# Four more merge units ahead, a first gather with its own product, and six early pieces of the first expert

**Profiler page.** How to read it: one execution, slowest core, us unless ns; L and a number is a source line. 1 busy time by engine, 2 the same in 40 slices (tenths; PEclk the granted TensorE clock), 3 DMA queues, 4 the chain that set the end, 5 groups by cost and what they waited for, 6 DMA issues and landing times. The chain is left out here.

```text
span 2706.1 us, 41174 instructions
## 1 busy us (share of the span) xinstructions
PE 2590.4 (96%) x13541; PEld 2152.0 (80%) x13542; DVE 1637.3 (61%) x2208; ACT 1494.2 (55%) x2641; POOL 610.8 (23%) x706
## 2 busy tenths in 40 slices
PE   7999999899999999999799999579999999999997
PEld 6788777678888888888699999458788888888886
DVE  4401555388777777776534333578766677866673
ACT  4312776477766766666312221358666677766663
POOL 0000111045444444443000000022221222221221
PEclk9999999999999999999799999689999999999999
DMA  6454444586566546633744433379977779976783
GB/s 177 131 205 149 120 133 128 158 293 210 190 206 183 182 157 194 197 132 103 226 138 132 134 114 108 133 281 383 337 241 247 248 253 323 330 230 229 227 305 66
DMA packets 196351, 536.65 MB, mean 198 GB/s; under 512 B 19928, under 2 KB 70552, under 8 KB 191744
## 3 DMA queue, kind: packets, MB, share of 16 engines
q1 hardware_dynamic: 169616, 432.80, 46.3%
q0 software_dynamic: 26608, 102.17, 13.7%
HBM read 403.36 MB, written 131.53 MB: 198 GB/s over the span
## 5 line engine op out<-in xcount | busy, mean ns | idle before, releaser
L1076 POOL TENSOR_TENSOR sb_sig<-sb_sig,sb_R 128x512 f32<-128x512 f32 (+1 forms) x320 | 340.8, 1065 | 412.3 <-DVE sb_R L1017 412.1
L51 PE MATMUL ex_ps_h<-ex_wu_hi,ex_x_hi 128*128 128x512 f32 x816 | 323.1, 396 | 2.4 <-DVE ex_x_lo L1835 2.4
L53 PE MATMUL ex_ps_h<-ex_wu_hi,ex_x_lo 128*128 128x512 f32 x816 | 319.0, 391 | 0.0
L52 PE MATMUL ex_ps_h<-ex_wu_lo,ex_x_hi 128*128 128x512 f32 x816 | 318.7, 391 | 0.0
L1840 DVE TENSOR_TENSOR ex_wu_lo<-ex_w,ex_wu_hi 128x1024 fp32r<-128x1024 f32 x248 | 284.7, 1216 | 1.3 <-ACT ex_wu_hi L1698 1.2
L1017 DVE TENSOR_TENSOR_SCAN sb_R<-sb_z,sb_R,sb_zeros 128x512 f32<-128x512 f32 x192 | 245.6, 1279 | 56.8 <-ACT sb_z L945 56.4
L1845 DVE TENSOR_TENSOR ex_wd_lo<-ex_w,ex_wd_hi 128x1024 fp32r<-128x1024 f32 x200 | 239.4, 1218 | 40.7 <-ACT ex_wd_hi L1705 40.6
L1698 ACT CAST ex_wu_hi<-ex_w 128x1024 fp32r<-128x1024 f32 x248 | 240.1, 1056 | 7.9 <-DMA ex_w<-in_w_exp 7.6
L957 ACT CAST sb_aT_hi<-sb_pst 128x512 fp32r<-128x512 f32 (+1 forms) x320 | 168.3, 526 | 136.3 <-PE sb_pst L1104 133.0
L1025 DVE TENSOR_TENSOR sb_aT_lo<-sb_pst,sb_aT_hi 128x512 fp32r<-128x512 f32 (+1 forms) x320 | 192.3, 601 | 53.7 <-ACT sb_aT_hi L957 51.0
L944 ACT ACTIVATE sb_sig<-sb_z 128x512 f32<-128x512 f32 (+1 forms) x320 | 172.3, 539 | 82.6 <-PE sb_z L1097 81.2
(11 more groups left out here) (274 smaller groups left out, 6135.3 us busy)
## 6 DMA issues: line engine op xcount, KB each, us to landing
ex_w<-in_w_exp SPq DMA_DIRECT2D x384, 512.0 KB, 7.3
sb_w_hi<-wg_d SPq DMA_DIRECT2D x48, 512.0 KB, 3.6
sb_w_lo<-wg_d SPq DMA_DIRECT2D x48, 512.0 KB, 4.5
gates<-sb_go SPq DMA_DIRECT2D x64, 256.0 KB, 3.7
mo_gates<-gates SPq DMA_DIRECT2D x64, 256.0 KB, 3.7
h<-mo_rows POOLq DMA_DIRECT2D x17, 512.0 KB, 3.0
nt_x<-in_x SPq DMA_DIRECT2D x16, 512.0 KB, 4.4
vhl<-nt_vo SPq DMA_DIRECT2D x16, 512.0 KB, 5.5
```

Source lines behind the costliest of these rows:

```text
L51: nc.tensor.matmul(out, w_hi, x_hi, start=first, stop=False)
L52: nc.tensor.matmul(out, w_hi, x_lo, start=False, stop=False)
L53: return nc.tensor.matmul(out, w_lo, x_hi, start=False, stop=last)
L1076: nc.gpsimd.tensor_tensor(sig[:, j % 5, 0:width], sig[:, j % 5, 0:width], R[:, r, first:first + width], ALU.mult).then_inc(a_done, 1)
```

**Starting point.**

| What | Before |
|---|---|
| median of three runs | 2705.62 us |
| profiled execution, its own time | 2707.94 us |
| its span in the trace | 2706.1 us |
| TensorE busy | 2590.4 us (96%) |
| VectorE busy | 1637.3 us (61%) |
| ScalarE busy | 1494.2 us (55%) |
| GpSimd busy | 610.8 us (23%) |
| mean granted TensorE clock | 0.977 |
| mean DMA rate | 198 GB/s |

**Reference program.**

```python
gate = jax.nn.sigmoid((gates + b_gate).reshape(B, S, N_BRANCH, D))
merged = gate[:, :, 0] * (ya @ w_proj_a) + gate[:, :, 1] * (yb @ w_proj_b)
x = x + merged @ w_out
h2 = rms_norm(x, norm_ffn_g)
# routing of each row: best of 4 groups, then the best 2 of its 8 experts;
# rows sorted by expert, padded to blocks of 128 rows
yb = lax.map(expert_block, (xb, block_exp))   # (silu(x @ w1[e]) * (x @ w3[e])) @ w2[e]
y = jax.ops.segment_sum(yb * row_w[:, None], row_tok, num_segments=T + 1)[:T]
return x + y
```

**Change tried.** In the stick-breaking stage the first loads are reordered and waited for by column group, and its last loads bring, instead of two merge weight pieces, one piece and the first rows of the first branch. In the merge stage 12 units run ahead of the first row tile instead of 8; the router reads the un-normed row tile, with the norm's gain folded into the router weights and the row's scale applied to the logits; the first expert's first six up pieces are loaded, rounded and split behind the last three row tiles that precede the end, in an SBUF region that both stages share. In routing, the first block's list of rows comes from a product of its own with two columns, ahead of the table of all blocks. The cores of the diff:

```diff
+NEARLY = 6
@@ stick_breaking_and_gates
             load_head(0, slice(0, TC))
-            sp.dma_start(bias[:, :], b_gate).then_inc(bias_in, 16)
-            load_head(0, slice(TC, S))
             load_w(2)
             keep_w(0)
+            load_head(0, slice(TC, 2 * TC))
+            load_w(3)
+            load_head(0, slice(2 * TC, 3 * TC))
             load_v(0)
-            load_w(3)
             keep_w(1)
+            load_head(0, slice(3 * TC, S))
...
-                    for n in range(2):
-                        sp.dma_start(w[:, n, :, :], wp_tiles[n, :, :, :]).then_inc(wp_in[n], 16)
+                    sp.dma_start(w[:, 0, :, :], wp_tiles[0, :, :, :]).then_inc(first_in_next[0], 16)
+                    sp.dma_start(w[:, 1, :, :].rearrange("p k c -> p (k c)").rearrange("p (t s) -> p t s", t=4),
+                                 yaT[:, :, 0:2 * P].rearrange("t p s -> p t s")).then_inc(first_in_next[1], 16)
@@ merge_and_output_projection
+    AHEAD = NO + 4
+    def units_after(n):
+        return range(min(AHEAD + 4 * n, NU), min(AHEAD + 4 * n + 4, NU))
+    def early_after(n):
+        first = 2 * (n - (NT - 4))
+        return range(first, first + 2) if 0 <= first < NEARLY else range(0)
...
+            for n in range(NT):     # ScalarE
+                norm(n)
+                behind = units_after(n)
+                for u in behind[:1]:
+                    round_m(u)
+                take_x1T(n)
+                for u in behind[1:]:
+                    round_m(u)
+                for j in early_after(n):
+                    act.wait_ge(up_in[j % 2], (j // 2 + 1) * 16)
+                    act.wait_ge(unit_done, NU)
+                    nc.scalar.copy(w64[:, 0, j, :], up_slots[j % 2]).then_inc(up_rounded, 1)
...
-                nc.vector.tensor_tensor(logits[:, n, :], ps_l[:, 0:NR], b_bc[:, :], ALU.add).then_inc(l_read, 1)
+                nc.vector.scalar_tensor_tensor(logits[:, n, :], ps_l[:, 0:NR], rstd[:, n % 2:n % 2 + 1], b_bc[:, :],
+                                               ALU.mult, ALU.add).then_inc(l_read, 1)
...
-            for u in range(NO):
+            for u in range(AHEAD):  # TensorE
                 unit(u)
+            for k in range(KD):
+                pe.wait_ge(m_split, k + 1)
+                pe.wait_ge(w_split, NO + k + 1)
+                for hf in range(2):
+                    slices(0, hf, (k,))
...
+            for n in range(NT):
+                behind = units_after(n)
+                if len(behind):
+                    unit(behind[0])
+                    unit(behind[1])
+                    turn(n)         # waits for x1, no longer for h2
+                    unit(behind[2])
+                    route(n)
+                    unit(behind[3])
+                if n + 1 < NT:
+                    quarter(n + 1, 0, 0)
+                    if not len(behind):
+                        turn(n)
+                    quarter(n + 1, 0, 1)
+                    if not len(behind):
+                        route(n)
+                    quarter(n + 1, 1, 0)
+                    quarter(n + 1, 1, 1)
+            turn(NT - 1)
             route(NT - 1)
@@ routing_and_experts
-            pool.wait_ge(idx_ready, 1)
+            pool.wait_ge(h2_stored, NT * 16 + 32)
+            pool.wait_ge(table_step, FIRST_COLUMN)
             fetch(0)
-            pool.wait_ge(tab_ready, 1)
+            pool.wait_ge(table_step, TABLE)
...
-            for j in range(NPC):
+            for j in range(NEARLY):
+                nc.sync.sem_inc(w_in[j], 16)
+            for j in range(NEARLY, NPC):
                 sp.dma_start(wr[:, j, :], w_pieces[j, :, :]).then_inc(w_in[j], 16)
...
             for j in range(KD):
-                sp.wait_ge(up_split, j + 1)
+                if j >= NEARLY:
+                    sp.wait_ge(up_split, j + 1)
                 sp.dma_start(wr[:, j, :], w_pieces[NPC + j, :, :]).then_inc(w_in[j], 16)
...
-            nc.vector.memset(ps_y[:, :], 0.0).then_inc(y_clear, 1)     # VectorE; now on ScalarE
...
+            V.scalar_tensor_tensor(first[:, :, :], bc(hi.unsqueeze(2), [P, NA, 2]), 0.0,
+                                   bc(vals[:, :, :, :].rearrange("p k t c -> p (k t) c")[:, :, 0:1], [P, NA, 2]),
+                                   ALU.is_equal, ALU.mult)
+            for m in range(NA // GA):
+                part = slice(m * GA, (m + 1) * GA)
+                V.tensor_tensor(row1h[:, part, :], bc(iota.unsqueeze(1), [P, GA, P]),
+                                bc(lo[:, part].unsqueeze(2), [P, GA, P]), ALU.is_equal).then_inc(hot_ready, 1)
...
+            dve.wait_ge(summed, FIRST_SUMMED)
+            ch(V.tensor_scalar(tmp[:, 0:1], ps_f[:, 0:1], 0.0, trash1, ALU.is_equal, ALU.mult))
+            V.scalar_tensor_tensor(idx_all[:, 1:2], ps_f[:, 0:1], -1.0, tmp[:, 0:1], ALU.add, ALU.add) \
+                .then_inc(table_step, 1)
...
+                for a in range(m * GA, (m + 1) * GA):      # TensorE, after each group of row1h
+                    last = nc.tensor.matmul(ps_f, row1h[:, a, :], first[:, a, :], start=a == 0, stop=a == NA - 1)
```

More of the change, by code:

```diff
@@ L1085, in scores @@
                     pe.wait_ge(prep, 1)
-                    pe.wait_ge(first_in, 96)
-                if j % UH == 0 and h or j == 4:
-                    pe.wait_ge(head_in[u], (h // 2 + 1) * 96)
+                if h == g == r == 0:
+                    pe.wait_ge(first_in[ch], 96)
+                if j % UH == 0 and h:
+                    pe.wait_ge(head_in[u], (h + 1) // 2 * 96)
                 unit(pe, scan_done, j - 3)
@@ L1165, in merge_and_output_projection @@
     NS = 3
-    X1, H2, H2T = 1, 2, 0
+    H2T, X1, H2 = 0, 1, 2
     NGS = 3
-    READ = [2 + n * 5 // 4 for n in range(NO + 1)]
+    NU = NCH * NO
+    AHEAD = NO + 4
+    READ = [range(n + 2, n + 3) for n in range(NO - 2)] + [range(0), range(NO, NO + 1)]
+    READ += [range(n + 1, n + 2) for n in range(NO, AHEAD)]
+    LATE = range(AHEAD + 1, NW)
+    READ_BY = [2 + sum(len(some) for some in READ[:n + 1]) for n in range(AHEAD)]
     def piece(wp, wo, i):
         return wp[:, i, :, :].rearrange("p k c -> p (k c)") if i < NO else wo[:, i - NO, :]
+    def units_after(n):
[3 more added lines that the diff above has]
+        return range(first, first + 2) if 0 <= first < NEARLY else range(0)
     with ExitStack() as c:
@@ L1179, in merge_and_output_projection @@
         y_hi, y_lo = sb("mo_y_hi", [P, 2, 4, CT], F32R), sb("mo_y_lo", [P, 2, 4, CT], F32R)
-        last_slot = sb("mo_rows", [P, D])
-        rows = [stage[:, 0, :, :].rearrange("p k c -> p (k c)"), stage[:, 1, :, :].rearrange("p k c -> p (k c)"),
-                last_slot[:, :]]
+        third_slot = sb("mo_rows", [P, D])
+        flat = [stage[:, v, :, :].rearrange("p k c -> p (k c)") for v in range(2)]
+        rows = [flat[0], third_slot[:, :], flat[1]]
         y = sb("mo_y", [P, 4, CT])
@@ L1185, in merge_and_output_projection @@
         g_bc, ident = sb("mo_g", [P, D]), sb("mo_ident", [P, P])
[L1186 to L1188 removed]
+        wr, small = sb("mo_wr", [P, KD, NR]), sb("mo_small", [P, KD + 5])
+        g2T, rstd = small[:, 0:KD], small[:, KD:KD + 2]
+        eps, ssq, rms = (small[:, KD + i:KD + i + 1] for i in (2, 3, 4))
         x1, h2 = rows[X1], rows[H2]
[L1190 to L1191 removed]
+        x1T = rows[H2T].rearrange("p (k r) -> p k r", k=KD)
         ps_m = c.enter_context(nc.psum_tensor("mo_ps_m", [P, 3, 2, CT], F32))
@@ L1254, in _ @@
                 load_w(i)
-                if i == NS:
+                if i == NO:
                     load_y(1, 0)
[L1257 to L1260, removed]
+                if i == NO + 1:
+                    load_y(1, 1)
+                if i == NO + 2:
+                    sp.dma_start(ident[:, :], ident_d).then_inc(const_in, 16)
+                    sp.dma_start(wr[:, :, :], wr_d).then_inc(const_in, 16)
+                    sp.dma_start(g2T[:, :], g2T_d).then_inc(const_in, 16)
+            sp.wait_ge(y_split, 3)
+            sp.dma_start(g_bc[:, :], g2.partition_broadcast(P)).then_inc(const_in, 16)
+            for u in range(u, AHEAD + NGS):
                 load_gates(u)
@@ L1263, in _ @@
             sp.dma_start(b_bc[:, :], b_all.partition_broadcast(P)).then_inc(routing_in, 16)
[L1264 to L1269, removed]
+            for n in range(NT):
+                if n % 2 == 0 and n // 2 + 2 < NCH:
+                    load_y(n // 2 + 2, 0)
+                for u in units_after(n):
+                    if u + NGS < NU:
+                        load_gates(u + NGS)
+                if n % 2 == 0 and n // 2 + 2 < NCH:
+                    load_y(n // 2 + 2, 1)
+            for j in range(NEARLY):
+                if j == 0:
+                    sp.wait_ge(y_split, 2 * NCH)
+                if j == 1:
+                    sp.wait_ge(m_split, NU)
+                if j >= 2:
+                    sp.wait_ge(up_split, j - 1)
+                sp.dma_start(up_slots[j % 2], w_pieces[j, :, :]).then_inc(up_in[j % 2], 16)
```

(117 more changed lines are left out.)

242 lines of the change are left out of this document (132 added, 110 removed).

**After the run.** Change in run time: -0.14%.

| What | Before | After |
|---|---|---|
| median of 20 runs each, us | 2708.02 (2704.53 to 2711.21) | 2704.36 (2699.12 to 2707.69) |
| ratio, 95% interval | | 0.9986 (0.998 to 0.9992) |
| profiled execution, its own time, us | 2707.94 | 2705.57 |
| its span, us | 2706.1 | 2703.7 |
| TensorE busy, us | 2590.4 | 2608.2 |

The account below looks back on a forecast made before the run. The prediction took TensorE to bound the kernel wherever it is fed, with the change acting where it starves: merge ramp and routing. Gains of 12 + 2.5 + 9 + 1 + 4 + 1 = 29.5 us gave 2676 us, between 2661 and 2690.

Parts of the forecast that it names:

- the reordered loads: Stick-breaking stage: putting its loads in a new order was to gain 1 us.
- the first blocks: Experts' first block: six up pieces already split and earlier next-expert loads remove split pacing and part of DMA lag, 4 us.
- The start of the merge stage: Merge ramp: resident first piece and rows, plus four more units ahead where TensorE waits, were to gain 12 us.
- the 5 us of the forecast: Merge ramp: with first piece and rows resident, the first branch's matmuls were to start some 5 us sooner.
- The merge tail: Merge stage's end: last logits need no norm, 4 us gained; one more exposed residual add costs 1.5; net 2.5 us.
- The extra exposed row tile: Merge stage's end: one more row tile exposes its residual add, costing 1.5 us.
- Routing: Routing: first gather issued 9.5 us sooner, 9 us of it kept, plus 1 us from the memset taken off VectorE.
- tiny product: Routing: four one-hot operations of 1.23 us and this product precede the first gather, about 8 us in all.
- The other side: Merge row tiles: VectorE's added work delays each residual add, 2.5 us in 16 tiles, 40 us, ending 2716; slower: chance 0.02.

**Why the prediction was wrong.**

The forecast was 2676 us (2661 to 2690), the result 2704.4 against 2708.0 before: the direction was right, the size by far not. Of 29.5 us forecast the two profiled executions show 2.0 at the last down product. Of what is missing, 13.0 us went by the pace of the experts' blocks, 10.5 in the merge stage up to its last product with w_out, 3.8 by the reordered loads and 2.6 between the merge stage and the first block; the first blocks gave 2.5 more than forecast.

**The main cause, which no term of the sum held:** sharing the up weights' region between the merge and the experts' stage moved it in SBUF relative to the experts' rows, and each of the up product's 2448 matmuls then followed its predecessor after 233 instead of 227 ns. From the tenth block on, 42 blocks of 18.0 instead of 17.7 us gave back 13 us. With only the distance set back to a multiple of 256 bytes the changed kernel took 2692.2 us, 0.9942 of the kernel before; with only the distance spoilt, by an unused 64-byte tile, the kernel before took 2721.7 us, 1.0054. The step that failed is the silent one that the experts' blocks behind the first keep their pace, since the diff does not touch their code. It is not the only one: 2692.2 us is still outside the forecast's range, with some 15 of the 29.5 us.

**The start of the merge stage, forecast at 12 us:** the forecast put four more units into the time in which TensorE waited for its weights, and took that time as filled. This is the mis-sized term. From the end of the stick-breaking stage to the last w_out product the stage takes 426.9 us before and after (423.8 to 425.4 in later kernels with the same merge code, so up to 3 us of it vary). TensorE began 2.3 us earlier on the span and 5.1 us sooner after the stage before it, as the 5 us of the forecast said. But the units waited themselves: 0.6 us at each of four of the first eight for merge weights, and 5.2 us ahead of the four added ones for the second group's rows, and the clock fell to 0.50 again; over the first 100 us of the stage TensorE worked at 0.50 for 16.5 us, as for 16.7 before. The forecast took units to cost 2.9 us apiece, the pace of a filled pipeline; here the weight piece of each of the first eight is rounded by ScalarE and split by VectorE just ahead of it, and the starts of units four to eight were 3.6 to 3.7 us apart. Still the first row tile was ahead: it ended 66.0 us after the stage before, with four units of 2.9 us more in front of it, against 61.6, which is some 7 us gained. The second row tile lost them: it ended 29.7 us after the first, against 22.9. The residual add of the first row tile started 5.4 us after the tile's product instead of 0.9, since it waited for rows of x whose load stands behind the splits of the weight pieces; TensorE waited 0.9 and 1.7 us behind it, and the clock was 0.57 in the stretch after. This wait was not varied by itself, but in five kernels with the same merge code it goes with the second row tile's time: waits of 4.0 and 4.9 us with 25.7 and 26.2 us, waits of 6.9 to 7.7 us with 28.8 to 29.7. Taking the second group's roundings and splits out gained at most 1 us, so this one turn of buffers is not what sets the units' pace; which link of the work of ScalarE and VectorE leads was not settled.

**The merge tail, forecast at 2.5 us net:** the last logits no longer wait for the norm, and come 4.8 us sooner after the last product, where 4 was said. Some 2 us of that did not reach routing: VectorE's last merge operation ended at 1720.3 us and its first of routing started at 1724.2, where 1722.2 and 1723.9 stood before. What holds the engines at the border between the stages was not looked into. The extra exposed row tile is inside the stage's zero; the two last tiles end 15.3 us apart each, where one covered by four units adds about 13.5, so it cost 1.8 us, where 1.5 was said.

**Routing, forecast at 10 us with the memset taken off VectorE:** counted from the last logits it gave 6.6, and with the time lost at the border left out some 9. From the first one-hot to the gather's issue it took 10.2 us, where 18.1 stood before and about 8 was forecast. The step that failed there is the "tiny product" of two columns: its 32 matmuls took 7.0 us, since a stationary load of 128x128 goes with each, busy for 6.9 of the 7.0 us, at a granted clock of 0.50. Behind the gather all was kept but nothing more gained: the first up matmul starts 12.1 us after its issue in both, though the gather landed after 5.1 us instead of 7.5, as TensorE has three groups of the table's product ahead of the first block's transposes.

**The first blocks, forecast at 4 us:** with six up pieces split beforehand 6.5 us were gained up to the tenth block, mostly since the first block took 20.0 instead of 27.1 us. The blocks behind it that take longer than the rest (18.4 to 19.4 us after, 18.6 to 19.4 before) kept their time.

**The reordered loads, forecast to give 1 us:** they cost. The stick-breaking stage took 765.9 instead of 763.2 us; with the old order put back it took 763.6. The waits add up to 8.8 us before and 8.7 after; but between 521 and 600 us TensorE worked for 11.5 us at a granted clock of 0.50, against 6.6 us before and with the old order. The 4.9 us more at half the clock come to an estimated 2.4 us. One whole wait had been cheaper than four shorter ones.

**The other side:** the forecast's strongest rival, that VectorE's longer list would delay each row tile's residual add, did not come: all row tiles but the second and the last two keep 25.1 us each.

The Trainium skill's page "TensorE: Matmul & The Clock Gate", section "Step-by-step: what each phase is for", has it that TensorE reads the moving and the stationary operand through two independent ports, so that loading weights takes no read bandwidth from the running matmul. By that, where the two operands lie to each other would make no difference; here it did, with 227 or 233 ns from one matmul to the next, and the measurement decides. What in the reads makes the difference no run shows.

**What to carry to other kernels.**

When a change allocates, shares or reorders large tiles, compare the addresses of the pairs that TensorE reads together before believing a stage to be untouched; keep moving and stationary tiles a multiple of 256 bytes apart (64 and 128 more were tried, and both were slower), as a reorder of two small tiles here was worth 12 us. Read the pace of a stream from the starts of successive matmuls, not from a matmul's length or from the busy share, which was 100% in both. And before work ahead is counted as filling a ramp, ask whether its own inputs come from the engines that the ramp waits for, as the rounded and split weight pieces did here, and which later loads stand behind them, as the first rows of x did.

**What the runs showed of the hardware.**

The spacing of matmuls with 512 float32r columns, each with its own stationary load, at the full clock, by the distance of the two operands modulo 256 bytes:

| Distance modulo 256 | Spacing, ns | Where |
|---|---|---|
| 0 | 227 | up product before the change, and in the changed kernel realigned; w_out product in all traces |
| 32 | mostly 231 to 235 | the gates' product of the stick-breaking stage, before |
| 64 | 233 | up product of the changed kernel, also with both operands moved by 64 bytes, and of the kernel before with a 64-byte tile between them |
| 128 | 233 on average, mostly 229 or 237 and 238 | up product of the changed kernel with its rows and all behind them moved by 64 bytes |
| 128 | 232 | the first stage's product of values |

Only the up product was varied; the other rows are of other stages with other neighbours, and the gates' product from buffered rows, at distance 0, still shows 231. Which distances between these would cost less was not tried. All these starts are multiples of 32 bytes. The Trainium skill's page "SBUF — State Buffer", section "Operand start alignment", has it that an operand must start at a multiple of its element size, and that this is about legality, not speed. The runs agree that such places work, and show that they can cost 6 ns for each matmul.

A product of two columns was not short here: its 32 matmuls with 128x128 stationary loads took 7.0 us at a granted clock of 0.50, most of them 213 ns after the one before, and at the same clock the matmuls of the table with 192 columns were 213 ns apart too. The loads were busy for 6.9 of the 7.0 us.
